# Float32 products in place of split products, and loads of four chunks in a hybrid encoder layer

## The diff under test

Tall, kv and dt products are float32 products straight from the ring; the splits of x and of the weights, with their buffers and semaphores, are gone, and the convolution reads PSUM directly. One tall k tile is now one float32 product with 256 moving columns, one kv k tile two with 512. The bank of a tall chunk comes free when its convolution is done. A load carries four chunks (32 KB per partition); the ring has 14 chunks, so three full loads and two chunks more. The dt chunk has 1,024 columns, 1,152 before. Parts of the diff, a line of "..." where lines are left out:

```diff
-RING = 10 * CHUNK
-LOAD = 2 * CHUNK
+RING_CHUNKS = 14
+RING = RING_CHUNKS * CHUNK
+LOAD = 4 * CHUNK
 LANDINGS = 12
...
 def chunk_cols(kind, details):
     if kind == "dt":
-        return 2 * DT_HALF
+        return KT * SSD_HEADS
...
         ring = sbuf("ring", RING)
-        weights_place = list(place)
-        w_hi = sbuf("w_hi", 2, HALF, dtype=F32R)
-        w_lo = sbuf("w_lo", 2, HALF, dtype=F32R)
-        x_raw = sbuf("x_raw", 2, KT // 2, SEQ, at=weights_place)
-        assert weights_place[0] <= place[0]
         mixer_only = list(place)
-        x_hl = sbuf("x_hl", KT, 2, SEQ, dtype=F32R)
+        x_win = sbuf("x_win", KT, SEQ)
+        x_act = sbuf("x_act", 2, SEQ)
+        x_tm = sbuf("x_tm", 2, 2, GROUP_W)
+        mix = sbuf("mix", 2, 2, GROUP_HEADS, OWN)
         mixer_end = place[0]
...
-            def split_products(bank, step, *chunk):
-
-
-                for m in range(2):
-                    hi, lo = split_half(m, *chunk)
-                    for k in range(KT // 2):
-                        x = x_hl[:, KT // 2 * m + k]
-                        cols = slice(step * k, step * k + P)
-                        pe.matmul(bank, hi[:, cols], x.rearrange("p o t -> p (o t)"),
-                                  start=m == 0 and k == 0, stop=False, skip_group_check=True)
-                        mm = pe.matmul(bank[:, 0:SEQ], lo[:, cols], x[:, 0, :],
-                                       start=False, stop=m == 1 and k == KT // 2 - 1, skip_group_check=True)
-                    if m == 0:
-                        mm.then_inc(half_used, 1)
-                mm.then_inc(chunk_used, 1)
-
             def tall_chunk(c, g, f):
                 n = FEATS * g + f
                 if n < 2:
                     pe.wait_ge(kv_taken, n + 1)
                 else:
-                    pe.wait_ge(proj_taken, n - 1)
+                    pe.wait_ge(conv_done, n - 1)
                 bank = tall_ps[:, n % 2, :]
-                if f == 1:
-
-
-                    weights = chunk_here(c)
-                    for k in range(KT):
+                weights = chunk_here(c)
+                for k in range(KT):
+                    if f == 1:
+
                         mm = pe.matmul(bank[:, 0:3 * (REACH + OWN)], weights[:, P * k:P * k + P],
                                        x_own[:, k:k + 1, :].to_broadcast([P, 3, REACH + OWN]),
                                        start=k == 0, stop=k == KT - 1)
-                    mm.then_inc(chunk_used, 1)
-                    return
-                split_products(bank, P, "tall", g, f)
+                    else:
+                        mm = pe.matmul(bank[:, 0:SEQ], weights[:, P * k:P * k + P], x_win[:, k, :], start=k == 0, stop=k == KT - 1)
+                mm.then_inc(chunk_used, 1)
 
...
                 elif kind == "dt":
 
-                    pe.wait_ge(x_hi_done, 2)
-                    pe.wait_ge(x_lo_done, 2)
-                    split_products(y_ps, SSD_HEADS, "dt")
+                    pe.wait_ge(x_landed, 16)
+                    weights = chunk_here(c)
+                    for k in range(KT):
+                        mm = pe.matmul(y_ps[0:SSD_HEADS, 0:SEQ], weights[:, SSD_HEADS * k:SSD_HEADS * k + SSD_HEADS], x_win[:, k, :],
+                                       start=k == 0, stop=k == KT - 1)
+                    mm.then_inc(chunk_used, 1)
...
                 elif kind == "kv":
+                    weights = chunk_here(c)
                     for m in range(2):
                         k = 2 * details[0] + m
-                        hi, lo = split_half(m, "kv", *details)
-                        x = x_hl[:, k, :, SEQ - KEYS:SEQ]
                         for n in range(2):
-                            cols = slice(KV_WIDTH * n, KV_WIDTH * n + KV_WIDTH)
-                            pe.matmul(tall_ps[:, n, :], x[:, 0, :], hi[:, cols], start=k == 0, stop=False)
-                            pe.matmul(tall_ps[:, n, :], x[:, 0, :], lo[:, cols], start=False, stop=False)
-                            mm = pe.matmul(tall_ps[:, n, :], x[:, 1, :], hi[:, cols], start=False, stop=k == KT - 1)
-                        if m == 0:
-                            mm.then_inc(half_used, 1)
+                            at = HALF * m + KV_WIDTH * n
+                            mm = pe.matmul(tall_ps[:, n, :], x_win[:, k, SEQ - KEYS:SEQ], weights[:, at:at + KV_WIDTH],
+                                           start=k == 0, stop=k == KT - 1)
                     mm.then_inc(chunk_used, 1)
...
-                elif kind in ("dt_split", "kv_split", "tall_split"):
-                    chunk = (kind.removesuffix("_split"),) + details
-                    weights, index = weights_of(chunk_of[chunk]), split_index[chunk]
-                    wait_landed(act, places[chunk_of[chunk]][0])
-                    if index == 0:
-                        act.wait_ge(x_lo_done, 2)
-                    for m in range(2):
-                        wait_half_free(act, index, m)
-                        cols = half_columns(chunk[0], m)
-                        A(w_hi[:, m, 0:cols.stop - cols.start], weights[:, cols], ACT.Copy).then_inc(hi_done, 1)
...
-                    if f != 1:
-                        wait_chunk(act, chunk_of["tall", g, f])
-                        A(low[:, n % 2, :], tall_ps[:, n % 2, SEQ:], ACT.Copy).then_inc(low_copied, 1)
...
-                if n:
-                    dve.wait_ge(conv_done, n)
-                else:
+                if n == 0:
                     wait_turn(dve, turn_of["dt_turn",])
-                if f == 1:
-                    wait_chunk(dve, chunk_of["tall", g, f])
-                    V.tensor_copy(proj[:, 0:REACH + OWN], tall_ps[:, n % 2, 0:REACH + OWN]).then_inc(proj_taken, 1)
-                else:
-                    dve.wait_ge(low_copied, (FEATS - 1) * g + (f if f else 1))
-                    V.tensor_tensor(proj[:], tall_ps[:, n % 2, 0:SEQ], low[:, n % 2, :], ALU.add).then_inc(proj_taken, 1)
-                dve.wait_ge(proj_taken, n + 1)
+                wait_chunk(dve, chunk_of["tall", g, f])
+                proj = tall_ps[:, n % 2, :]
...
-                elif kind in ("dt_split", "kv_split", "tall_split"):
-                    chunk = (kind.removesuffix("_split"),) + details
-                    weights, index = weights_of(chunk_of[chunk]), split_index[chunk]
-                    for m in range(2):
-                        dve.wait_ge(hi_done, 2 * index + m + 1)
-                        cols = half_columns(chunk[0], m)
-                        n = cols.stop - cols.start
-                        V.tensor_tensor(w_lo[:, m, 0:n], weights[:, cols], w_hi[:, m, 0:n].bitcast(F32), ALU.subtract
-                                        ).then_inc(lo_done, 1)
```

More of the change, by code:

```diff
@@ L23 @@
 F32 = mybir.dt.float32
-F32R = mybir.dt.float32r
 ACT = mybir.ActivationFunctionType
@@ L75 @@
 CHUNK = 2048
-RING = 10 * CHUNK
-LOAD = 2 * CHUNK
+RING_CHUNKS = 14
+RING = RING_CHUNKS * CHUNK
+LOAD = 4 * CHUNK
 LANDINGS = 12
 TUPLES = 6
-TAIL = 15
-IN_FLIGHT = 2 * LOAD
 TURNS = 3
@@ L85 @@
 HALF = CHUNK // 2
-DT_HALF = (KT // 2 + 1) * SSD_HEADS
 REACH = CONV_TAPS - 1
@@ L138, in schedule @@
     lights(FIRST_LIGHTS)
-    add("x_split")
-    add("dt_split")
     add("dt", chunk=True)
-    add("kv_split", 0)
     add("dt_sum")
@@ L145, in schedule @@
         add("kv", n, chunk=True)
-        if n < KT // 2 - 1:
-            add("kv_split", n + 1)
-        else:
-            add("tall_split", 0, 0)
         if n == 0:
@@ L179, in schedule @@
             add("tall", g, f, chunk=True)
-            following = {0: (g, 2), 1: None, FEATS - 1: (g + 1, 0)}.get(f, (g, f + 1))
-            if f and following and following[0] < SSD_GROUPS:
-                add("tall_split", *following)
             add("convolve", g, f)
@@ L186, in schedule @@
                 add(kind, *details, turns=turns)
-            if f == 0:
-                add("tall_split", *following)
             group = LIGHTS_PER_GROUP if g < SSD_GROUPS - 1 else LIGHTS_LAST_GROUP
@@ L325, in hybrid_trunk @@
         cb = sbuf("cb", 2, OWN)
-        mix = sbuf("mix", 2, 2, GROUP_HEADS, OWN)
-        low = sbuf("low", 2, SEQ)
-        proj = sbuf("proj", SEQ)
+        dt_raw = sbuf("dt_raw", SEQ)
         conv = sbuf("conv", 2, SEQ)
@@ L331, in hybrid_trunk @@
         c_act = sbuf("c_act", 2, OWN)
-        x_act = sbuf("x_act", 2, SEQ)
-        x_tm = sbuf("x_tm", 2, 2, GROUP_W)
         z_act = sbuf("z_act", 2, QUAD_W)
@@ L369, in hybrid_trunk @@
         x_landed = sem("x_landed")
-        x_hi_done, x_lo_done = sem("x_hi_done"), sem("x_lo_done")
-        hi_done, lo_done = sem("hi_done"), sem("lo_done")
-        half_used = sem("half_used")
         load_landed = [sem(f"load_landed{n}") for n in range(LANDINGS)]
@@ L379, in hybrid_trunk @@
         kz_zeroed = sem("kz_zeroed")
-        low_copied, proj_taken = sem("low_copied"), sem("proj_taken")
         conv_done, conv_act = sem("conv_done"), sem("conv_act")
```

(38 more changed lines are left out.)

## The computation

```python
def token_mixer(x, ...):
    proj = x @ w_in                       # 2048 wide in; z, xbc, dt, q, k, v, ga, gb
    xbc = silu(causal_depthwise_conv(xbc, conv_w, conv_b))
    dt = softplus(dt + dt_bias)
    y = ssd_chunked(xs, dt, a, bm, cm)    # 8 groups, heads of 64, state 128
    y_ssd = rms_norm_by_group((y + d_skip * xs) * silu(z)) * ssd_norm_w
    y_att = sliding_window_sink_attention(q, k, v, sinks)
    merged = sigmoid(ga) * (y_ssd @ w_pa) + sigmoid(gb) * (y_att @ w_pb)
    return merged @ w_o

x = layer_norm(ALPHA * x + token_mixer(x, ...))
x = layer_norm(ALPHA * x + (silu(x @ w_gate) * (x @ w_up)) @ w_down)    # hidden 5632
```

## Where the time went without the edit

| | before |
|---|---|
| time, median of 3 (lowest to highest) | 1052.2 us (1050.42 to 1054.12) |
| profiled execution: its time, span of its slowest core | 1050.44 us, 1048.7 us |
| spans of the 8 cores | 1042.7 to 1048.7 us |
| DMA moved, mean rate | 352.59 MB, 336 GB/s |
| busy: TensorE, VectorE, ScalarE | 730.2, 279.7, 203.4 us |
| chain that ended last | DMA 70%, PE 19%, DVE 5%, ACT 4% |
| L573 hi products (PE), 640 | 233.9 us |
| L575 lo products (PE), 640 | 181.0 us |
| L760 rounding (ACT), 98; L1038 subtraction (DVE), 98 | 98.6 us; 115.7 us |

### Profiler output for the unedited kernel

One profiled execution on the slowest core, in us unless ns is written; L12 is line 12 of the kernel. 1 busy time (PEld: TensorE's weight loads), 2 busy tenths in 40 slices (PEclk: granted clock), 3 DMA queues, 4 the chain that ended last, 5 costly groups with the idle time before them and its releaser, 6 DMA issues.

```text
span 1048.7 us, 10370 instructions; the slowest of 8 cores (1042.7 to 1048.7 us)
## 1 busy us (share of the span) xinstructions
PE 730.2 (70%) x4457; PEld 370.2 (35%) x4457; DVE 279.7 (27%) x478; ACT 203.4 (19%) x300; POOL 2.3 (0%) x12
## 2 busy tenths in 40 slices
PE   1688898989888898899976655545555555455454
PEld 0345566756666575666631211001100011100001
DVE  1244563547463744556520001000000000000001
ACT  2243432425353434233410000000000000000000
POOL 0000000000000000000000000000000000000000
PEclk9898999999999999999996756666656676755767
DMA  9999999999999999999999999999999999999994
GB/s 276 342 341 340 344 336 344 339 343 345 339 343 336 345 344 338 343 338 346 339 340 341 341 345 344 341 346 343 343 342 344 342 340 342 344 339 347 339 343 178
DMA packets 25692, 352.59 MB, mean 336 GB/s; under 512 B 2856, under 2 KB 3116, under 8 KB 3628
## 3 DMA queue, kind: packets, MB, share of 16 engines
q1 hardware_dynamic: 25640, 351.94, 98.3%
q10 hardware_dynamic: 8, 0.00, 0.0%
HBM read 351.67 MB, written 0.26 MB: 336 GB/s over the span
## 4 chain that ended last, share of the span: by engine, by line
DMA 70%; PE 19%; DVE 5%; ACT 4%; issue 2%; SPq 0%; DVEq 0%; ACTq 0%
DMA ring_sb<-weights 70%; PE wide_ps L540 7%; PE tall_ps L573 6%; PE tall_ps L575 3%; DVE w_lo_sb L1038 2%; ACT w_hi_sb L760 2%; DVE conv_sb L933 1%; PE turn_ps L610 1%; PE y_ps L573 1%; ACT L798 0%; PE turn_ps L500 0%; SPq L457 0%; DVE proj_sb L920 0%; PE tall_ps L632 0%; DVE conv_sb L926 0%
## 5 line engine op out<-in xcount | busy, mean ns | idle before, releaser
L573 PE MATMUL tall_ps<-x_hl_sb,w_hi_sb 128*128 128x512 f32 x640 | 233.9, 407 | 41.9 <-DVE w_lo_sb L1038 41.7
L540 PE MATMUL wide_ps<-ring_sb,x_t_sb 128*32 128x512 f32 (+1 forms) x768 | 139.2, 864 | 120.8 <-DMA ring_sb<-weights 120.1
L575 PE MATMUL tall_ps<-x_hl_sb,w_lo_sb 128*128 128x256 f32 x640 | 181.0, 283 | 0.0
L1038 DVE TENSOR_TENSOR w_lo_sb<-ring_sb,w_hi_sb 128x1024 fp32r<-128x1024 f32 (+1 forms) x98 | 115.7, 1213 | 198.0 <-ACT w_hi_sb L760 197.7
L573 PEld LDWEIGHTS tall_ps<-x_hl_sb,w_hi_sb 128*128 128x128 f32 x640 | 122.3, 191 | 103.8 <-issue 75.9
L760 ACT ACTIVATE w_hi_sb<-ring_sb 128x1024 fp32r<-128x1024 f32 (+1 forms) x98 | 98.6, 1043 | 137.5 <-DMA ring_sb<-weights 119.4
L575 PEld LDWEIGHTS tall_ps<-x_hl_sb,w_lo_sb 128*128 128x128 f32 x640 | 123.0, 192 | 0.0
L540 PE MATMUL wide_ps<-ring_sb,hidden_t_sb 128*32 128x512 f32 (+2 forms) x368 | 71.7, 919 | 58.1 <-DMA ring_sb<-weights 57.3
L540 PEld LDWEIGHTS wide_ps<-ring_sb,x_t_sb 128*32 128x32 f32 x768 | 26.0, 141 | 231.0 <-DMA ring_sb<-weights 185.3
L540 PE MATMUL wide_ps<-ring_sb,pack_sb 128*32 128x512 f32 x640 | 82.6, 628 | 21.9 <-DMA ring_sb<-weights 21.8
L1112 DVE TENSOR_TENSOR hidden_sb<-gate_h_sb,wide_ps 128x512 f32<-128x512 f32 (+1 forms) x3 | 1.9, 644 | 264.3 <-PE wide_ps L540 264.3
(11 more groups left out here) (163 smaller groups left out, 428.6 us busy)
## 6 DMA issues: line engine op xcount, KB each, us to landing
ring_sb<-weights SPq DMA_DIRECT2D x151, 2048.0 KB, 24.7
ring_sb<-weights SPq DMA_DIRECT2D x15, 1536.0 KB, 24.7
ring_sb<-weights SPq DMA_DIRECT2D x2, 1792.0 KB, 23.5
x_raw_sb<-x_win SPq DMA_DIRECT2D x1, 2048.0 KB, 18.7
ring_sb<-weights SPq DMA_DIRECT2D x2, 1024.0 KB, 24.1
ring_sb<-weights SPq DMA_DIRECT2D x1, 1600.0 KB, 34.1
pack_sb<-pack SPq DMA_DIRECT2D x1, 803.0 KB, 7.3
ring_sb<-weights SPq DMA_DIRECT2D x1, 512.0 KB, 21.3
```

What stands on the lines that cost most here:

```text
L540: mm = pe.matmul(wide(w)[OWN * j:OWN * j + OWN, first:first + n], stationary(w, k), weights[:, n * j:n * j + n], start=k == 0 and not begu ...
L573: pe.matmul(bank, hi[:, cols], x.rearrange("p o t -> p (o t)"), start=m == 0 and k == 0, stop=False, skip_group_check=True)
L575: mm = pe.matmul(bank[:, 0:SEQ], lo[:, cols], x[:, 0, :], start=False, stop=m == 1 and k == KT // 2 - 1, skip_group_check=True)
L1038: V.tensor_tensor(w_lo[:, m, 0:n], weights[:, cols], w_hi[:, m, 0:n].bitcast(F32), ALU.subtract).then_inc(lo_done, 1)
```

## Timing with the edit

New time over old: 1.0077, so slower.

| | before | after |
|---|---|---|
| time, median | 1051.78 us (8 runs, 1050.42 to 1054.53) | 1061.91 us (8 runs, 1056.17 to 1139.91) |
| ratio of the undisturbed runs, 95% interval | | 1.0077 [1.0058, 1.0095] |
| profiled execution: its time, slowest span | 1050.44, 1048.7 us | 1057.71, 1056.0 us |
| spans of the 8 cores | 1042.7 to 1048.7 us | 1043.3 to 1056.0 us |
| busy: TensorE, VectorE, ScalarE | 730.2, 279.7, 203.4 us | 749.8, 150.4, 90.7 us |

The kernel became 0.8% slower. The runs of the change also scatter more. A run in which the cores of one die were held at a clearly lower clock (here the one of 1139.91 us, with four cores at a mean of 0.73 to 0.75) is in no ratio of this document.

The account below looks back on a forecast made before the run. The prediction took the kernel as bound by DMA from end to end, at 342 GB/s. It summed 1052.2 - 0.2 (fewer bytes) + 3 (likeliest idle DMA) to 1055 us, range 1045 to 1067.

Parts of the forecast that it names:

- slower as the likeliest side: Whole kernel: chance 0.40 for slower by over 0.3%, 0.35 for within 0.3%, 0.25 for faster by over 0.3%.
- No gain in rate from loads with rows of 32 KB: Load stream, both halves: no gain, at most 1%; the rival, 345 GB/s with TensorE keeping up, gives 1042 us.
- A float32 k tile costs 0.43 to 0.46 us: Mixer tall chunks: 256 float32 columns take 0.43 to 0.46 us, before 0.35; 51 to 70 us more over 40 chunks.
- TensorE comes to the pace of the stream or falls behind it, and what the ring's three places for loads can't hold becomes idle DMA: Mixer: TensorE lags 0 to 19 us, three slots allow some 6 to 10, the rest idles DMA 0 to 10.
- The sum, 1052.2 - 0.2 + 3, with 3 us for all idle DMA: Whole kernel: 1052.2 us before, less 0.2 for 64 KB fewer bytes, plus 3 as likeliest idle DMA, likeliest 1055.
- The granted clock in the mixer: TensorE's clock in the mixer: the prediction names no change of it and gives it no size or chance.
- Taking work from VectorE and ScalarE off the path: ScalarE and VectorE: work taken from them is not on the path that sets the end, worth nothing by itself.

## Looking back

### Why the prediction was right, and which term was too small

It forecast 1055 us (1045 to 1067) against 1052.2, with slower as the likeliest side; the kernel took 1061.91 against 1051.78, ratio 1.0077 [1.0058, 1.0095].

The main cause, as far as it is shown, is that two parts of the change meet. The kernel is bound by DMA. The float32 products took from TensorE the idle time that let it keep up in the mixer: a tall chunk went from 5.75 to 7.01 us, TensorE on core 4 from 267 to 295 busy us of the 300 between 200 and 500 us, and from there every delay of TensorE frees a place of the ring late. And loads of four chunks free and fill the ring in steps twice as large, which leaves less room for such a delay (argued from the plan of the loads, not measured by itself). On four cores of one chip, which in the profiled runs were not held at a reduced clock in the mixer, the mean span was (medians over 5 to 13 runs) 1044.8 us for the kernel before, 1045.8 and 1046.0 us with float32 products and loads of two chunks, 1045.6 us with loads of four chunks and tall chunks cut to 13 of 16 k tiles (5.7 us), and 1048.8 us with loads of four chunks and tall chunks at full length, even with the places of the loads moved so that no load stalled at the start. In the result both came with a stall at the start, which is the loads' alone: of 5.8 us that the mean core was behind at 1000 us, 2.4 were that stall and 1.9 were idle DMA between 500 and 600 us.

A TensorE without any idle time also costs by itself. With the kernel before otherwise untouched and its tall chunks stretched to 7.36 us by one more float32r product for each k tile, the time rose by the ratio 1.0084 [1.0051, 1.0118], with 6 to 12 us of idle DMA per core. But the unaltered change, with 7.01 us, had 1.001 [0.998, 1.004] on that chip, so this doesn't give its loss.

Point by point:

- *No gain in rate from loads with rows of 32 KB.* Right. The eight cores together moved 2,729 GB/s from 200 to 500 us, 2,733 before. The Trainium skill, "HBM Reference", section "Specifications (TRN2)", gives about 358 GB/s as a core's share when both of a pair stream; the 339 to 343 GB/s of every core here stand just below it with rows of 16 and of 32 KB alike.
- *A float32 k tile costs 0.43 to 0.46 us.* Right: 0.438 us. The rows bear 0.465 (half of the 0.93 us of four wide products of 512 columns); the lower end stands in none of them. The Trainium skill, "FP8 and Floating Point Precision", section "TensorE Precision Notes", says that true FP32 takes 4 passes through the array; four passes of 256 columns at 2.4 GHz would be 0.427 us, an estimate by that page, and the trace agrees within 3%.
- *TensorE comes to the pace of the stream or falls behind it, and what the ring's three places for loads can't hold becomes idle DMA.* Right as a mechanism: 0.7 to 3.5 us of idle DMA per core between 500 and 600 us, 1.9 on average, where 3 was forecast as likeliest. With 13 of 16 k tiles it was gone on every core.
- *The sum, 1052.2 - 0.2 + 3, with 3 us for all idle DMA.* This is the step that was too small; the measured difference is about 10 us of medians, 8 by the ratio. What it had reasoned out is 1.9 us of that. It left out a stall at the start: the chunk for dt has 1,024 columns, so the second load is 7,168 wide, the third starts at column 15,360, and the fifth load, placed at 8,192 to 16,384, has to wait for the third's chunks too, for 12 used chunks in place of 8. DMA was idle for 0.8 to 3.9 us per core around 60 us; with the third load moved to column 16,384 this idle time was gone on all eight cores. It could have been read from the plan of the loads before any run. It also left out that the slowest core ends later than the mean by more: spans of 1043.3 to 1056.0 us, 1042.7 to 1048.7 before. That the time still fell between 1045 and 1067 us is owed to the width of that range, and in part to luck.
- *The granted clock in the mixer* was taken as given. With float32 products and loads of two chunks, two cores that were granted 0.90 between 200 and 500 us ended at 1065 and 1067 us and the six at 1.00 at 1045 to 1048 us, in one execution; with 13 of 16 k tiles the same two, at 0.93, were the fastest of their run. So idle time on TensorE makes a reduced clock harmless; that the kernel before has enough of it is inferred, since it wasn't profiled on that chip. In the result the profiled run was one of the faster ones (1057.71 us, no such stretch); in a run of 1065.7 us the cores with a mean clock of 0.832 to 0.837 took 1060.5 to 1064.0 us and those at 0.844 to 0.852 took 1054.6 to 1055.8. That these runs had the same reduced stretches in the mixer is inferred, as they weren't profiled.

What stays open: why the cores move their data less evenly at full DMA share. Loads of four chunks are enough for it on one chip: with 13 k tiles the cores of a run lay 12 us apart (median of ten runs), against 4 us for the kernel before; with float32 products and two-chunk loads it was 3 and 6 us on the six undisturbed cores there. But on another chip the unaltered change and the kernel with 13 k tiles and the loads of before both had 9 us, and the kernel before 8. Most of core 4's loss beyond its 4.9 us of idle DMA lies here. Nor is it settled in time how much the loads alone cost: loads of four with 13 k tiles gave 1.0039 [1.0016, 1.0063] on one chip, loads of two with 13 k tiles 1.0021 [0.9991, 1.0051] on another. And on that other chip, where the kernel before took 1060.87 us, the unaltered change gave 1.001 [0.998, 1.004]; that a slower stream leaves TensorE more time fits it, but wasn't tested.

### What to carry to other kernels

In a kernel bound by DMA, the idle time of TensorE is what absorbs its clock and its uneven work: before spending it, compare the work of a stage with the stream's time for that stage, and ask what happens at nine tenths of the clock. Loads of two chunks lost less to a full TensorE here than loads of four, so weigh two such changes together. Taking work from VectorE and ScalarE off the path (129 and 113 us here) gained nothing, while the 20 us more on TensorE, which was nearly full in the mixer, went with a loss. And when a ring has few large slots, print the plan of the loads: one load of another width can leave a later one across two slots, so that it waits for the next one's work too.

### What the runs showed of the hardware that had not been expected

- A third value of the granted clock. Cores 6 and 7 of one chip showed stretches at 0.81 in the mixer, between the full 2.4 GHz (1.00) and 1.2 GHz (0.50), with TensorE busy for 94% or more of the time from 200 to 500 us; cores 4 and 5 of the same die stayed at 0.96 or more on average. A tall chunk took 8.52 us in them and 7.01 outside. It came to about 250 us of the run with float32 products and loads of two chunks in 14, and about 100 us with 13 of 16 k tiles, on both cores of the pair nearly alike. It isn't bound to float32: on another chip four cores of the stretched kernel before, whose tall products are float32r, had some 45 us of it after 520 us, where it cost little. The Trainium skill, "TensorE: Matmul & The Clock Gate", section "Seeing it yourself", names this value, 13/16 of 2.4 GHz, as a peak-current limit that takes a whole die. The value of 0.81 agrees; here it took two cores of a die and not the other two, and where they differ the measurement decides. That the stretches here come from that limit is not shown.
- At full DMA share the cores don't all move the same: 339 to 343 GB/s in one execution, the two cores of a pair (0 and 1, and so on) within 1 GB/s of each other, with the sum of all eight nearly unchanged.
- The DMA of a core ended over a shorter time with loads of four chunks. In stretches of 2 us the share of core 4 fell from 0.94 to nothing in 12 us before (1030 to 1042 us) and from 0.95 in 6 us after (1044 to 1050 us). Why wasn't tried.
